# A different order of work around the change of head in an eight-head latent attention

**Trace summary.** How to read it: one execution, slowest core, us unless ns; L and a number is a source line. 1 busy time by engine, 2 the same in 40 slices (tenths; PEclk the granted TensorE clock), 3 DMA queues, 4 the chain that set the end, 5 groups by cost and what they waited for, 6 DMA issues and landing times. The chain is left out here.

```text
span 2854.9 us, 56498 instructions
## 1 busy us (share of the span) xinstructions
PE 2569.6 (90%) x19511; PEld 1617.6 (57%) x19512; DVE 1604.0 (56%) x2737; ACT 1447.7 (51%) x2130; POOL 910.0 (32%) x568
## 2 busy tenths in 40 slices
PE   6889779999999999999999799957999999999991
PEld 2455446666666666666666555534666555666551
DVE  3566635454545455454545245476666778676863
ACT  3566536565556556465656322225444556455633
POOL 0000026354545545453535300222222233223330
PEclk9999889999999999999999899967999999999996
DMA  7222138676766858585858733568877989898957
GB/s 248 89 89 94 39 78 161 119 154 117 150 132 137 157 114 158 109 159 98 160 105 153 209 136 125 133 161 287 272 242 241 320 305 371 274 305 257 361 164 265
DMA packets 761442, 517.28 MB, mean 181 GB/s; under 512 B 617352, under 2 KB 635144, under 8 KB 761360
## 3 DMA queue, kind: packets, MB, share of 16 engines
q1 hardware_dynamic: 742352, 457.79, 58.8%
q0 software_dynamic: 19040, 58.86, 8.0%
HBM read 307.31 MB, written 59.57 MB: 129 GB/s over the span
## 5 line engine op out<-in xcount | busy, mean ns | idle before, releaser
L858 POOL TENSOR_TENSOR attend_split<-attend_prob,attend_split 128x1024 f16<-128x1024 f32 (+1 forms) x256 | 601.6, 2370 | 572.5 <-ACT attend_split L908 572.5
L901 ACT ACTIVATE attend_prob<-attend_s_ps,attend_neg_max 128x1024 f32<-128x1024 f32 (+1 forms) x384 | 342.8, 896 | 418.5 <-DVE attend_neg_max L986 418.5
L980 DVE TENSOR_REDUCE attend_mx<-attend_s_ps 128x1 f32<-128x512 f32 (+1 forms) x640 | 395.3, 636 | 194.5 <-PE attend_s_ps L1087 179.7
L97 PE MATMUL attend_o_ps<-attend_v,attend_pT 128*128 128x128 f16 x2304 | 394.1, 219 | 7.7 <-DMA attend_pT<-attend_split 7.1
L99 PE MATMUL attend_o_ps<-attend_v,attend_pT 128*128 128x128 f16 x2304 | 394.2, 219 | 0.0
L98 PE MATMUL attend_o_ps<-attend_v,attend_pT 128*128 128x128 f16 x2304 | 394.2, 219 | 0.0
L908 ACT ACTIVATE attend_split<-attend_prob 128x1024 f16<-128x1024 f32 (+1 forms) x256 | 297.2, 1161 | 4.1
L1083 PE MATMUL attend_s_ps<-attend_kThi,attend_qThi 128*128 128x512 f16 (+1 forms) x640 | 229.4, 358 | 22.3 <-ACT attend_prob L901 13.5
L97 PEld LDWEIGHTS attend_o_ps<-attend_v,attend_pT 128*128 128x128 f16 x2304 | 225.9, 98 | 9.8 <-DMA attend_pT<-attend_split 4.6
L1085 PE MATMUL attend_s_ps<-attend_kThi,attend_qTlo 128*128 128x512 f16 (+1 forms) x640 | 229.4, 359 | 0.0
L1084 PE MATMUL attend_s_ps<-attend_kTlo,attend_qThi 128*128 128x512 f16 (+1 forms) x640 | 229.4, 359 | 0.0
(11 more groups left out here) (285 smaller groups left out, 5488.8 us busy)
## 6 DMA issues: line engine op xcount, KB each, us to landing
shared<-in_w_up SPq DMA_DIRECT2D x64, 1024.0 KB, 8.2
down_raw<-in_w_down SPq DMA_DIRECT2D x64, 1024.0 KB, 9.6
shared<-in_w_gate SPq DMA_DIRECT2D x32, 1024.0 KB, 9.4
gate_raw<-in_w_gate SPq DMA_DIRECT2D x32, 1024.0 KB, 11.5
shared<-in_mod_w SPq DMA_DIRECT2D x8, 2048.0 KB, 8.1
project_x_t<-in_xc SPq DMA_DIRECT2D x9, 1024.0 KB, 8.3
attn<-attend_o_out SPq DMA_DIRECT2D x128, 64.0 KB, 1.6
route_at<-attn SPq DMA_DIRECT2D x16, 512.0 KB, 3.7
```

The source lines that it names most:

```text
L97: pe.matmul(out, lhs[0], rhs[0], start=first, stop=False)
L858: pool.tensor_tensor(split[part][par][:, 1, :], prob[:, cols[part][0]:cols[part][1]], split[part][par][:, 0, :], ALU.subtract).then_inc(lo ...
L901: act.activation(prob[:, k0:k1], row[:, k0:k1], ACT.Exp, bias=neg_max[:, 1:2], scale=SOFTMAX_SCALE, accum_out=rsum[:, n:n + 1]).then_inc(s ...
L980: step.did(dve.tensor_reduce(mx[:, c:c + 1], s_ps[:, c, 0:SB[c][1]], AX.X, ALU.max))
```

**Old kernel.**

| What | us |
|---|---|
| median of 3 runs (2853.69 to 2861.16) | 2859.45 |
| the profiled execution itself | 2856.58 |
| its span | 2854.9 |
| TensorE busy in the span | 2569.6 (90%) |
| GpSimd busy on the low halves, 256 of them | 601.6, mean 2.370 |
| ScalarE exponentials, 384 | 342.8, mean 0.896 |
| start of the first fill of head 0, and of head 2 | 367.07, 832.50 |
| last matmul of projection; ScalarE's table load in attention | 352.00; 355.50, lasting 1.28 |
| head 2: end of its first scores; start of its third fill of values; start of its third and fourth scores | 855.4; 870.65; 874.26, 883.92 |
| on TensorE: scores of a step; an output; a fill of 512 values | 4.9; 3.0; 1.35 |
| a steady step, two ends of low halves apart | 7.87 |

**Reference program.**

```python
def mla_project(h, w_dq, g_q, w_uq, w_dkv, g_kv, w_ukv, ang):
    q = (rmsnorm(h @ w_dq, g_q) @ w_uq).reshape(B, L, MLA_HEADS, MLA_NOPE + MLA_ROPE)
    ...
    kv = (c_kv @ w_ukv).reshape(B, L, MLA_HEADS, MLA_NOPE + MLA_V)
    ...
def attend(qn, qr, kn_, kr_, v_):
    s = (jnp.einsum('bqhd,bkhd->bhqk', qn, kn_) + jnp.einsum('bqhd,bkd->bhqk', qr, kr_)) * scale
    return jnp.einsum('bhqk,bkhd->bqhd', softmax_f32(s, v_.dtype), v_)
...
y_l = o.transpose(1, 0, 2, 3, 4).reshape(B, S, MLA_HEADS * MLA_V) @ w_o
```

**Modification.** The weights of head 0 (queries, keys, values) are loaded by GpSimd during projection, into a tile that now lives through both stages; only head 0's rows of `w_o` are loaded when attention begins. The split of a head's weights is parted in two: `split_weights` (queries, keys, values) and `split_w_o`. For head 0, `split_w_o` comes behind the fills of queries and keys. At a change of head, TensorE makes the two outputs left from the head before between the fills of queries and of keys, and behind the fills of keys, ahead of the new head's first scores. The fills of values stand partly between the scores of step 0 and step 1 (two on TensorE, three on ScalarE and VectorE) and partly behind those of step 1. The splits of the next head's weights move into steps 2 and 3: `split_weights` on ScalarE ahead of the exponentials of step 2, `split_w_o` ahead of those of step 3; on VectorE behind the row maxima of step 2 and of step 3. The Pool loop, its waits included, stays as it was.

```diff
@@ -281,6 +281,11 @@
...
             sp.wait_ge(mod_row_out, 16 * NGL + 1)
+        @block.gpsimd
+        def _(pool):
+            pool.wait_ge(w_ready, 3)
+            load_head(pool, io, keep["w_raw"], 0, keep["w_raw_in"])
+
         @block.scalar
@@ -723,6 +728,14 @@
...
+def load_head(pool, io, w_raw, h, loaded):
+
+    for dst, src, k in ((w_raw[:, 0:RC, :], io["w_uq"], RC), (w_raw[:, RC:RC + KC, :], io["w_uk"], KC),
+                        (w_raw[:, RC + KC:RC + 2 * KC, :], io["w_uv"], KC)):
+        src = src[ds(h, 1)] if not isinstance(h, int) else src[h:h + 1]
+        pool.dma_start(dst, src.rearrange("a (k p) n -> p (a k) n", p=P)).then_inc(loaded, 16)
+
+
 SB = [(c * BANK, min(BANK, KEYS - c * BANK)) for c in range(-(-KEYS // BANK))]
@@ -745,7 +758,7 @@
...
         NW = RC + 2 * KC
-        w_raw = sb("w_raw", [P, NW, P])
+        w_raw = keep["w_raw"]
         w_o_raw = sb("w_o_raw", [P, D])
@@ -819,10 +832,11 @@
...
             def head(h, first=False):
+                if not first:
+                    for par in range(2):
+                        store(h - 1, NT - 2 + par, par)
                 for par in range(2):
                     turn(h, 0, par)
-                    if not first:
-                        store(h - 1, NT - 2 + par, par)
                 with sp.Fori(1, HALF_NT) as i:
@@ -838,15 +852,15 @@
...
         @block.gpsimd
         def _(pool):
-            def load(h):
-                for dst, src, k in ((w_raw[:, 0:RC, :], io["w_uq"], RC), (w_raw[:, RC:RC + KC, :], io["w_uk"], KC),
-                                    (w_raw[:, RC + KC:NW, :], io["w_uv"], KC)):
-                    src = src[ds(h, 1)] if not isinstance(h, int) else src[h:h + 1]
-                    pool.dma_start(dst, src.rearrange("a (k p) n -> p (a k) n", p=P)).then_inc(w_in, 16)
+            def load_o(h):
                 rows = ds(h * P, P) if not isinstance(h, int) else slice(h * P, h * P + P)
                 pool.dma_start(w_o_raw[:, :], io["w_o"][rows, :]).then_inc(w_in, 16)
-            load(0)
+            def load(h):
+                load_head(pool, io, w_raw, h, w_in)
+                load_o(h)
+
+            load_o(0)
             for part in range(2):
@@ -879,8 +893,14 @@
...
             def split_weights(h):
-                act.wait_ge(w_in, 64 * h + 64)
+                if isinstance(h, int) and h == 0:
+                    act.wait_ge(keep["w_raw_in"], 16 * 3)
+                else:
+                    act.wait_ge(w_in, 64 * h + 16)
                 act.activation(w_h[0][:, :, :], w_raw[:, :, :], ACT.Copy, scale=WS).then_inc(w_hi, 1)
+
+            def split_w_o(h):
+                act.wait_ge(w_in, 64 * h + 16)
                 act.activation(w_o_chunk(0, h), w_o_raw[:, :], ACT.Copy, scale=WS).then_inc(w_hi, 1)
@@ -890,8 +910,9 @@
...
                     fill(n + QB + c, tb[(QB + c) % 2], kT[0][:, k0:k0 + w], w, 1 / WS)
-            def values(h):
-                for c, (k0, w) in enumerate(SB):
+            def values(h, c0, c1):
+                for c in range(c0, c1):
+                    w = SB[c][1]
                     fill(FILLS * h + QKF + c, tb[(QKF + c) % 2], v[:, c * KPB:c * KPB + w // P, 0, :], w, 1 / WS)
@@ -923,12 +944,19 @@
...
             def head(h, first=False, last=False):
                 queries_keys(h)
-                for par in range(2):
-                    step(h, 0, par, first=first)
-                values(h)
+                if first:
+                    split_w_o(h)
+                step(h, 0, 0, first=first)
+                values(h, 0, 3)
+                step(h, 0, 1, first=first)
+                values(h, 3, NS)
                 if not last:
                     split_weights(h + 1)
-                with act.Fori(1, HALF_NT) as i:
+                step(h, 1, 0)
+                if not last:
+                    split_w_o(h + 1)
+                step(h, 1, 1)
+                with act.Fori(2, HALF_NT) as i:
                     for par in range(2):
@@ -956,22 +984,30 @@
...
             def split_weights(h):
+                dve.wait_ge(w_hi, 2 * h + 1)
+                dve.scalar_tensor_tensor(out=w_h[1][:, :, :], in0=w_raw[:, :, :], scalar=WS, in1=w_h[0][:, :, :],
+                                         op0=ALU.mult, op1=ALU.subtract).then_inc(w_ready, 1)
+
+            def split_w_o(h):
                 dve.wait_ge(w_hi, 2 * h + 2)
-                for lo, raw, hi in ((w_h[1][:, :, :], w_raw[:, :, :], w_h[0][:, :, :]),
-                                    (w_o_chunk(1, h), w_o_raw[:, :], w_o_chunk(0, h))):
-                    dve.scalar_tensor_tensor(out=lo, in0=raw, scalar=WS, in1=hi, op0=ALU.mult, op1=ALU.subtract).then_inc(w_ready, 1)
-
-            def queries_keys(h):
+                dve.scalar_tensor_tensor(out=w_o_chunk(1, h), in0=w_o_raw[:, :], scalar=WS, in1=w_o_chunk(0, h),
+                                         op0=ALU.mult, op1=ALU.subtract).then_inc(w_ready, 1)
+
+            def queries_keys(h, first):
                 n = FILLS * h
...
                     s = slice(c * BANK, (c + 1) * BANK)
                     fill(n + c, tb[c % 2], qT[0][:, s], qT[1][:, s], BANK, 1 / WS)
+                if not first:
+                    inverse(h * NT - 1, 1)
+                    output(h * HALF_NT - 1, 0)
                 for c, (k0, w) in enumerate(SB):
...
                     fill(n + QB + c, tb[(QB + c) % 2], kT[0][:, s], kT[1][:, s], w, 1 / WS)
-            def values(h):
-                for c, (k0, w) in enumerate(SB):
+            def values(h, c0, c1):
+                for c in range(c0, c1):
+                    w = SB[c][1]
                     s = slice(c * KPB, c * KPB + w // P)
@@ -1000,29 +1036,36 @@
...
             STEP = NS + 2
-            def step_of(h, i, par, old=True, out=True):
+            def step_of(h, i, par, between=None):
                 st = h * NT + 2 * i + par
                 chunk_max(st, 0)
-                if old:
+                if not (isinstance(i, int) and i + par == 0):
                     inverse(st - 1, 1 - par)
...
                     chunk_max(st, c)
                 row_max()
-                if out:
+                if between:
+                    between(h + 1)
+                if not (isinstance(i, int) and i == 0):
                     output(h * HALF_NT + i - 1, par)
             def head(h, first=False, last=False):
-                queries_keys(h)
-                step_of(h, 0, 0, old=not first, out=not first)
-                step_of(h, 0, 1, out=not first)
-                values(h)
-                if not last:
-                    split_weights(h + 1)
-                with dve.Fori(1, HALF_NT) as i:
-                    step.enter((i - 1) * (2 * STEP), 2 * STEP)
+                queries_keys(h, first)
+                if first:
+                    split_w_o(h)
+                else:
+                    output(h * HALF_NT - 1, 1)
+                step_of(h, 0, 0)
+                values(h, 0, 3)
+                step_of(h, 0, 1)
+                values(h, 3, NS)
+                step_of(h, 1, 0, None if last else split_weights)
+                step_of(h, 1, 1, None if last else split_w_o)
+                with dve.Fori(2, HALF_NT) as i:
+                    step.enter((i - 2) * (2 * STEP), 2 * STEP)
                     for par in range(2):
                         step_of(h, i, par)
-                step.leave(HALF_NT - 1)
+                step.leave(HALF_NT - 2)
@@ -1044,15 +1087,17 @@
...
                     pe.wait_ge(b_free, n - 1)
-            def queries_keys(h):
+            def queries_keys(h, first):
                 n = FILLS * h
-                pe.wait_ge(w_ready, 2 * h + 2)
+                pe.wait_ge(w_ready, 2 * h + 1)
                 for c in range(QB):
...
                                          [t[:, k, c * BANK:(c + 1) * BANK] for t in cqT], k == 0, k == RC - 1)
                     ins.then_inc(b_full, 1)
+                if not first:
+                    output(h, 0, 0)
                 for c, (k0, w) in enumerate(SB):
@@ -1060,9 +1105,10 @@
...
                     ins.then_inc(b_full, 1)
-            def values(h):
+            def values(h, c0, c1):
                 n = FILLS * h + QKF
-                for c, (k0, w) in enumerate(SB):
+                for c in range(c0, c1):
+                    k0, w = SB[c]
                     wait_bank(n + c)
@@ -1101,12 +1147,13 @@
...
             def head(h, first=False):
-                queries_keys(h)
-                for par in range(2):
-                    scores(h, 0, par)
-                    if not first:
-                        output(h, 0, par)
-                values(h)
+                queries_keys(h, first)
+                if not first:
+                    output(h, 0, 1)
+                scores(h, 0, 0)
+                values(h, 0, 2)
+                scores(h, 0, 1)
+                values(h, 2, NS)
                 with pe.Fori(1, HALF_NT) as i:
@@ -2135,6 +2182,8 @@
...
```

(3 more changed lines are left out.)

**Effect.** New time over old: 1.0165, so slower.

The kernel with the change takes 2905.39 us (median of 4 runs, 2900.52 to 2909.96); the kernel before, run beside it, takes 2858.80 us. The ratio is 1.0165, 95% interval 1.0143 to 1.0187: slower by 46.6 us. The profiled execution is the slowest of the four, 2909.96 us, 53.4 us above the profiled one of the kernel before, so differences between the two traces are to be held against 53.4 and not against 46.6.

A forecast was written before the change was run, and what follows sets the result against it. Attention was taken as bound by TensorE, with only short waits at the change of head to recover. 2859.45 - 8.8 (start, head 0) + 13 (fill order) + 44 (GpSimd's stop) + 4 (clock) gave 2912 us, range 2885 to 2928.

The forecast's parts named there:

- the larger: Second loss: GpSimd stops behind step 1 until both weight splits are done and loads; 44 us over six heads.
- The start: First fill of attention: starts near 359.3 us instead of 367.07, 7.8 us less, with the weights already there.
- Head 0: First head of attention: about 1 us less, besides the 7.8 us of the first fill.
- The order of the fills: VectorE takes the third value fill before step 1's maxima; fourth scores 1.9 us later in seven heads, 13 us.
- The stop: GpSimd free at T+36.4 (T: end of first scores), fifth scores T+40 instead of T+33.6; 7.3 us per head with late transpose.
- a lower clock: TensorE after its waits: a lower clock may add a few us, counted as 4 in the sum.
- a late transpose: Behind GpSimd's stop: counted with the later fifth scores in some 7.3 us in each of six heads.
- Absorbed by slack: GpSimd's stop is lost in slack and outputs between fills hide the waits: 2836 us; any faster result had 0.07.
- The strongest way to the other side: Slack absorbs GpSimd's stop; the start's 8 us and some 2 us per head remain gained, 2836 us; faster 0.07.

**Why the prediction was right, and which of its terms missed.**

The forecast was slower, 2912 us in 2885 to 2928, and the kernel took 2905.39 us against 2858.80, 46.6 us more. The main cause is the one that was forecast as the larger: GpSimd stops ahead of step 2's low halves until both weight splits are done, and the change moved the second split into step 3. TensorE waits 6.1 to 6.3 us for it in each of the six heads for which GpSimd still loads, and then runs at half clock. With the changed kernel's stop alone parted in two, so that each load waits for its own split only, the kernel took 2856.9 us, ratio 0.9994 to the kernel before: the whole loss gone. With the splits alone moved, on the kernel before, it took 2888.9 us (2854.9 before, in the same group of runs), and with the stop parted there too 2842.3 us (2857.7 before).

Point by point:

- **The start, 7.8 us less.** Right. TensorE's first wait in attention fell from 14.43 to 6.52 us, and the early load alone brought 6.5 us (2848.4 against 2854.9). In the trace itself the first fill came only 6.4 us earlier, since the end of projection moves from execution to execution; over the eight traces it starts at 366.8 us in the mean of the four kernels without the early load and at 359.0 with it.
- **Head 0, about 1 us less besides.** Too small. Before, head 0 took 157.8 us, since it had waits of 2.2 and 4.5 us and half-clock stretches behind its first scores. With the change and the stop parted it took 153.75, 4.0 us less. With the early load alone it took 158.3, so the 4.0 us come from the order and the moved splits together. With the stop it took 161.4.
- **The order of the fills, 1.9 us more per head.** Right in size as a net. The forecast was that the fourth scores come 1.9 us later, with all that the change moves. The third fill of values stands ahead of step 1's maxima on VectorE; the third scores started 15.2 us behind the end of the first ones (892.65 against 877.48), where 15.3 was forecast, and the fourth 53.0 us behind the first fill (902.85 against 849.81), where 53.3 was and the kernel before has 51.4. Head 6, which has no stop, took 155.25 us against 153.83, 1.4 more, and heads 1 to 5 with the stop parted 155.62, 1.8 more. Behind the wait of 3.87 us ahead of the third scores come 7 to 12 matmuls at half clock, 1.5 to 2.5 us (2.3 in head 3), and these take up the wait that would otherwise stand ahead of the fourth scores: where they are short, a rest of it stays, and the two add up to 1.9 us each time (1.68 and 0.26 us, 1.49 and 0.42; 1.31 and 0.63 in a kernel whose wait and load on GpSimd stood one pair of steps later).
- **What the 1.9 us are made of.** The prediction did not say this. The order costs more, and the moved splits give part of it back. With the splits alone moved and the stop parted, a head took 152.05 us, 1.8 less than before and 3.6 less than with the order besides. With the order alone, the splits in their old place, a head took 160.4 us, 6.6 more than before, and the kernel 2897.3 against 2854.9.
- **The stop, 7.3 us in each of six heads, and 4 us in all for a lower clock.** Right as a mechanism, off in its parts. Measured against the kernel with the stop parted: 163.87 - 155.62 = 8.2 us in each of heads 1 to 5 and 161.4 - 153.75 = 7.6 in head 0, 49 us in all, where 44 + 4 were forecast. The release of GpSimd had been put at 33 us behind the end of the first scores, its first low half's end at 38.8 and the fifth scores at 40; the fifth scores came at 39.7 (917.18 against 877.48). The idle was 6.29 us, where the scores were forecast 6.4 us late. The rest of the 7.3 us, 0.9 us for a late transpose, did not come as a wait: the scores ahead of it ran slower and gave it the time. Its last part landed at 923.86 us and the output began at 924.05; at full clock the scores would have ended near 922.1 by an estimate, 1.8 us ahead of the landing. The clock was mis-sized: 10 matmuls of 512 columns started 0.43 us apart instead of 0.22, 2.0 us per stop and 12 us in six heads, not 4. Transpose and clock together were put at 1.6 us per stop (0.9 and 4/6) and took 2.0, so the two misses nearly cancel, and that is luck.
- **Absorbed by slack.** The strongest way to the other side was 2836 us: the stop lost in slack, with the start's gain and 2 us per head left. The slack was not there. ScalarE may not overwrite the probabilities before GpSimd has read them, and there is one buffer of them; GpSimd was free only 4.8 us after the row maximum of step 3 (913.60 against 908.8).

In the kernel with the change the granted clock was 0.50, the level of 1.2 GHz, behind the waits of 3.87 and 6.29 us; in three heads it fell some 6 matmuls behind the former. In the kernel before it stayed 1.00 behind waits of 1.5 to 1.6 us. The Trainium skill, TensorE: Matmul & The Clock Gate, "Wait — 56ns, not 53.3ns?", gives start-to-start times of 426.7 ns cold and 215.7 ns warm for 512 columns; the trace agrees (0.43 and 0.22 us).

GpSimd did not take up step 2's low halves while it waited, though both high halves were there by 906.3 us and it began at 913.6: its instructions ran in the order of the program. The Trainium skill, Perfetto Trace Analysis, "Tensor Engine Instruction (MATMUL, LD_WEIGHTS)", says that "ACT/DVE/GPSIMD are strict FIFO"; by that rule a wait in GpSimd's stream holds all that stands behind it, as here.

A first attempt to take the stop away misled. With wait and load simply put one pair of steps later, the kernel took 2878.0 us, 23 us above the kernel before beside it, where the change costs 46.6: some 23 us less and not 52. The waits of 6.3 us were gone, but 1 MB of loads then ran beside the transposing DMAs, of which one per head took 9.8 to 10.6 us to land instead of 4.9, and TensorE waited 1.9 to 2.8 us for a transpose in each of the six heads, in four of them with half clock behind. That was a cost of the new place, not a second limit, as the parted stop showed with 155.62 us per head.

**What to carry to other kernels.**

When an operation moves on one engine, look through the streams of all others for a wait on its semaphore: the waiter that nobody edited now stops at a later time, and everything behind it in that stream stops too. Let each wait ask for the one result that its next instruction needs: the same moved splits cost 34 us with one wait for both, and gained 15 us with two waits and the load parted in the same way. An engine that is a third busy can still hold the kernel up if the buffer that it reads is reused at once, and a load moved out of its way should be looked at again beside the transfers that run in its new place.

**What the runs showed of the hardware.**

- A wait of TensorE costs more than its length. Behind the waits of 3.8 to 6.3 us ahead of scores came 7 to 14 matmuls of scores at 1.2 GHz, 1.3 to 2.9 us more; behind those of 1.1 to 1.7 us came none. Between them it varied: in the kernel with the load one pair later, waits of 2.05, 2.08, 2.44 and 2.75 us were followed by half clock and those of 1.93 and 2.30 us were not, and with the order alone one of 3.2 us in head 0, close behind a stretch at half clock, was not either.
- A stretch at half clock can be free in part: the scores behind the 3.87 us wait took up to 7.2 instead of 4.9 us in heads 1 to 7 of the kernel with the change, and of that the first 1.9 us only took the place of the next wait, which stood at 0.42 us where they took 6.4 and was gone where they took 7.2.
- Loads from GpSimd's queue and transposes from the sync engine's queue slowed each other: with 1 MB of loads beside them the last 512 KB landed in 7.6 us instead of 4.6, a transpose in 9.8 instead of 4.9. With 512 KB alone beside them these landed in 5.1 to 5.9 us and the slowest transpose of a head in 7.2 to 8.4. The Trainium skill, DMA: Bandwidth & Descriptors, "Queues, rings and completion order", says that each DMA engine takes turns between its queues packet by packet; by that rule both are stretched while they overlap, as these numbers show.
